# A mixer's output projection made head by head inside the loop of heads

## What was changed

The output projection of head `g = i-2` is made in pass `i`, which makes the loop one pass longer. Each head's 128 rows of the weight are fetched to `wo_raw` and split by ScalarE and VectorE; the gated output of a head is split into `o_hi`/`o_lo`, which hold one head. Ten parts (8 output tiles of the 512 latent tokens, and 2 groups of 4 output tiles for the 128 context tokens) go through PSUM bank 7, which they share with the modulation blocks, and VectorE adds each part, times the gate, to `xT`. The last head's parts use six banks. The modulation blocks are placed elsewhere in the pass, and their columns are now copied out one block at a time by ScalarE. The 4 dense units are gone. Renamed semaphores are left out below.

```diff
+LAST_BANKS = (7, 2, 3, 4, 5, 6)
+OUTS = KT + 2
@@ SyncE
             for q in range(MOD_LATE):
...
+                if q % LATE_PER_HEAD == LATE_PER_HEAD - 1:
+                    h = q // LATE_PER_HEAD
...
+                    if h >= 2:
+                        sp.wait_ge(sem("wo_lo"), h - 1)
+                    sp.dma_start(wo_raw[:, h % 2, :], dn_w_out[0, h * P:(h + 1) * P, :]).then_inc(sem("wo_in"), 16)
@@ GpSimd
             def o_low(f):
                 need(pool, "ohi", f + 1)
-                pool.tensor_tensor(act_lo[:, f, :], of[:, :], act_hi[:, f, :].bitcast(F32), ALU.subtract)\
-                    .then_inc(sem("olo"), 1)
+                need(pool, "out_mm", OUTS * f)
+                pool.tensor_tensor(o_lo[:, :], of[:, :], o_hi[:, :].bitcast(F32), ALU.subtract).then_inc(sem("olo"), 1)
...
             heads()
-            pairs(2, U_DN_OUT, LATE_ON_SLOT)
@@ TensorE
+            def turn_late():
+
+                need(pe, "mp", made["turn"] + 1)
+                need(pe, "mod_kept", made["turn"])
+                for m in range(2):
+                    mm = pe.matmul(psum[:, 7, MOD_COL + 2 * m:MOD_COL + 2 * m + 2], mp[:, made["turn"] % 2, m * P:(m + 1) * P],
+                                   sel32[:, :], start=True, stop=True)
+                mm.then_inc(sem("mp_turned"), 1)
+                made["turn"] += 1
+
+            def mod_late(i):
+
+                need(pe, "out_evac", made["out"])
+                if i > 0:
+                    turn_late()
+                if i == LATE_PER_HEAD:
+                    return
...
+            def out_part(g, j):
+
+                need(pe, "mp", made["mod"])
+                need(pe, "mod_kept", made["turn"])
+                if g < H - 1:
+                    need(pe, "out_evac", made["out"])
+                else:
+                    need(pe, "out_evac", made["out"] - (min(j, len(LAST_BANKS) - 1)))
+                if j == 0:
+                    need(pe, "wo_lo", g + 1)
+                    need(pe, "olo", g + 1)
+                bank = 7 if g < H - 1 else LAST_BANKS[j % len(LAST_BANKS)]
+                span = slice(TC, T) if j < KT else slice(0, TC)
+                for i, m in enumerate((j,) if j < KT else range(4 * (j - KT), 4 * (j - KT) + 4)):
+                    out = psum[:, bank, :] if j < KT else psum[:, bank, i * P:(i + 1) * P]
+                    for n, (w, v) in enumerate(((wo_hi, o_hi), (wo_hi, o_lo), (wo_lo, o_hi))):
+                        mm = pe.matmul(out, w[:, g % 2, m * P:(m + 1) * P], v[:, span], start=(n == 0), stop=(n == 2))
+                mm.then_inc(sem("out_mm"), 1)
+                made["out"] += 1
@@ TensorE, heads(): the order in a pass
-                for i in range(-1, H + 1):
+                for i in range(-1, H + 2):
...
                     if more:
-                        mod_late(a, 0)
+                        mod_late(0)
                     if h:
                         scan_prompt_u(i)
-                    if more:
-                        turn_late(a, 0)
-                        mod_late(a, 1)
+                    if outs:
+                        out_part(g, 0)
+                    if more:
                         gram(a)
+                    if outs:
+                        out_part(g, 1)
                     if h:
                         scan_k(i, 0)
                     if more:
-                        turn_late(a, 1)
-                        mod_late(a, 2)
+                        mod_late(1)
                     if h:
                         scan_w(i, 0)
+                    if outs:
+                        out_part(g, 2)
                     if more:
                         key_sums(a)
+                    if outs:
+                        out_part(g, 3)
                     if h:
                         scan_u(i, 0)
+                    if more:
+                        mod_late(2)
+                    if h:
                         scan_k(i, 1)
-                    if more:
-                        turn_late(a, 2)
-                        mod_late(a, 3)
+                    if outs:
+                        out_part(g, 4)
+                    if more:
                         turn_values(a)
+                    if outs:
+                        out_part(g, 5)
                     if h:
                         scan_w(i, 1)
                     if more:
-                        turn_late(a, 3)
-                        mod_late(a, 4)
+                        mod_late(3)
+                    if outs:
+                        out_part(g, 6)
+                    if more:
                         turn_keys(a)
                         decay(a, 0)
+                    if outs:
+                        out_part(g, 7)
                     if h:
                         scan_u(i, 1)
                     if more:
+                        mod_late(4)
                         decay(a, 1)
                     if h:
                         scan_k(i, 2)
+                    if outs:
+                        out_part(g, 8)
                     if more:
                         queries(a)
-                        turn_late(a, 4)
                     if h:
                         scan_w(i, 2)
-                    if f >= 0:
+                    if outs:
+                        out_part(g, 9)
+                    if 0 <= f < H:
                         turn_output(a, f)
...
-            square_units(2, U_DN_OUT, act_hi, act_lo)
@@ VectorE
+            def wo_low(f):
+                need(dve, "wo_hi", f + 1)
+                need(dve, "out_mm", OUTS * (f - 1))
+                dve.tensor_tensor(wo_lo[:, f % 2, :], wo_raw[:, f % 2, :], wo_hi[:, f % 2, :].bitcast(F32), ALU.subtract)\
+                    .then_inc(sem("wo_lo"), 1)
+
+            def out_added(g, j):
+
+                need(dve, "mod_evac", 2)
+                need(dve, "out_mm", OUTS * g + j + 1)
+                bank = 7 if g < H - 1 else LAST_BANKS[j % len(LAST_BANKS)]
+                if j < KT:
+                    ins = dve.scalar_tensor_tensor(out=xT[:, j, TC:T], in0=psum[:, bank, :], scalar=mod[:, 16 + j, 1:2],
+                                                   in1=xT[:, j, TC:T], op0=ALU.mult, op1=ALU.add)
+                else:
+                    for i, m in enumerate(range(4 * (j - KT), 4 * (j - KT) + 4)):
+                        ins = dve.scalar_tensor_tensor(out=xT[:, m, 0:TC], in0=psum[:, bank, i * P:(i + 1) * P],
+                                                       scalar=mod[:, 16 + m, 0:1], in1=xT[:, m, 0:TC],
+                                                       op0=ALU.mult, op1=ALU.add)
+                ins.then_inc(sem("out_evac"), 1)
```

More of the change, by code:

```diff
@@ L30 @@
 U_DN_IN, N_DN_IN = 0, 16
[L31 to L35, removed]
+U_FFN, N_FFN = 16, 2
+U_SC_IN, N_SC_IN = 48, 12
+U_SC_OUT, N_SC_OUT = 60, 4
+U_MOE = 64
+OUTS = KT + 2
 PER_EXPERT = 16
@@ L210, in build @@
             mp = sb("mp", [P, 2, 256], F32, r2)
+        with ExitStack() as r6:
+            sb("r6_gap", [P, 6 * UNIT + 2 * KT * T], F32, r6)
+            wo_raw = sb("wo_raw", [P, 2, D], F32, r6)
+            o_hi = sb("o_hi", [P, T], F32R, r6)
+            o_lo = sb("o_lo", [P, T], F32R, r6)
+        with ExitStack() as r7:
+            sb("r7_gap", [P, 6 * UNIT + 2 * KT * T + FT * T], F32, r7)
+            wo_hi = sb("wo_hi", [P, 2, D], F32R, r7)
+            wo_lo = sb("wo_lo", [P, 2, D], F32R, r7)
         with ExitStack() as r3:
@@ L378, in _ @@
                 .then_inc(sem("y_stored"), 16)
-            sp.wait_ge(sem("split"), U_DN_OUT)
+            sp.wait_ge(sem("split"), N_DN_IN)
             for q in range(MOD_LATE):
@@ L385, in _ @@
                     .then_inc(sem(f"loaded{q % 2}"), 16)
-            pairs(2, lambda i, s: square_unit(dn_w_out[0], i * 2 + s, s), "split", U_DN_OUT,
-                  ("mod_used", 2 * MOD_FIRST + MOD_LATE))
+                if q % LATE_PER_HEAD == LATE_PER_HEAD - 1:
+                    h = q // LATE_PER_HEAD
+                    if h == 0:
+                        sp.wait_ge(sem("stored0"), 16 * 8)
+                        sp.wait_ge(sem("stored1"), 16 * 8)
+                    if h >= 2:
+                        sp.wait_ge(sem("wo_lo"), h - 1)
+                    sp.dma_start(wo_raw[:, h % 2, :], dn_w_out[0, h * P:(h + 1) * P, :]).then_inc(sem("wo_in"), 16)
+            sp.wait_ge(sem("mod_used"), 2 * MOD_FIRST + MOD_LATE)
             with sp.Fori(0, N_FFN) as e:
@@ L733, in turn_first @@
                     mm.then_inc(sem("turned"), 1)
-            def mod_late(a, i):
-                q = LATE_PER_HEAD * a + i
+            made = {"mod": 0, "turn": 0, "out": 0}
+            def turn_late():
[12 more added lines that the diff above has]
+                    return
+                q = made["mod"]
                 pe.wait_ge(sem(f"loaded{q % 2}"), 16 * (N_DN_IN + q // 2 + 1))
@@ L745, in mod_late @@
                 across_tiles(out, range(4, 8), w[:, 4:8, :], False, True).then_inc(sem("mod_used"), 1)
```

(105 more changed lines are left out.)

58 lines of the change are left out of this document (24 added, 34 removed).

## The program it belongs to

```python
def deltanet_mixer(x, w_in, ..., w_out, s0_f, s0_b, grid):
    proj = x @ w_in
    ...
    o_f, s_f = chunk_gated_delta(q, k, v, g[:, :, 0], beta[:, :, 0], s0_f)
    o_b, s_b = chunk_gated_delta(rev(q), rev(k), rev(v), rev(g[:, :, 1]), rev(beta[:, :, 1]), s0_b)
    o = o_f + rev(o_b)
    o = rmsnorm(o, norm_w) * jax.nn.silu(z)
    return o.reshape(b, n, LIN_V) @ w_out, s_f, s_b      # (n, 8*128) @ (1024, 1024)

        mod = jax.nn.silu(cond) @ p["mod_w"][i] + p["mod_b"][i]
        sh1, sc1, g1, sh2, sc2, g2 = jnp.split(mod[:, None, :], 6, axis=-1)
        ...
        x = x + g1 * y
        h = rmsnorm(x, p["norm_w"][i, 1]) * (1 + sc2) + sh2
```

## Baseline

| | |
|---|---|
| time, median of 3 | 2604.55 us (2602.78 to 2614.41) |
| the profiled execution | 2605.07 us, span 2603.3 us |
| granted TensorE clock, mean | 0.911 |
| TensorE matmul / weight load busy | 2253.2 us (87%) / 2050.1 us (79%) |
| VectorE / ScalarE / GpSimd busy | 1173.1 us (45%) / 958.9 us (37%) / 889.8 us (34%) |

### One profiled run, no edit

The page is one execution under the profiler, slowest core; times in us unless marked ns, Lnnn a source line. Parts: engine busy times, 40 slices in busy tenths (PEclk is TensorE's granted clock), DMA queues, the critical chain, the costliest instruction groups (busy, mean ns, idle before and its releaser), DMA issues.

```text
span 2603.3 us, 45166 instructions
## 1 busy us (share of the span) xinstructions
PE 2253.2 (87%) x17758; PEld 2050.1 (79%) x17758; DVE 1173.1 (45%) x1452; ACT 958.9 (37%) x1299; POOL 889.8 (34%) x389
## 2 busy tenths in 40 slices
PE   5999888888888786999999979777899999999992
PEld 3999767776777686999999979777778877887781
DVE  5000044444444414121111140625778877887886
ACT  3000133444444402110110020001677776777773
POOL 3665122222222362664655436342121111111111
PEclk8999778888888888999999989887899999999996
DMA  6334232333332021231222111233899999999996
GB/s 223 122 115 167 77 106 90 106 107 105 106 107 92 16 65 49 68 96 39 81 81 78 60 50 64 64 89 138 296 341 351 369 364 332 352 369 363 343 361 236
DMA packets 293497, 431.91 MB, mean 166 GB/s; under 512 B 15825, under 2 KB 192074, under 8 KB 293322
## 3 DMA queue, kind: packets, MB, share of 16 engines
q1 hardware_dynamic: 264682, 380.28, 42.3%
q10 hardware_dynamic: 25104, 36.96, 4.1%
q0 software_dynamic: 3600, 13.11, 1.4%
HBM read 406.11 MB, written 27.85 MB: 167 GB/s over the span
## 4 chain that ended last, share of the span: by engine, by line
PE 73%; DVE 8%; issue 8%; ACT 5%; POOL 4%; DMA 2%; DVEq 0%; SPq 0%; POOLq 0%; ACTq 0%
PE psum L695 35%; PE psum L1070 12%; PE psum L1089 7%; PE psum L836 6%; POOL m_lo L459 2%; PE psum L715 2%; DMA raw<-in_mod_w_dram 2%; DVE cy L1749 1%; PE psum L811 1%; ACT m_hi L1550 1%; PE psum L777 1%; PE psum L1129 1%; ACT gb L1294 1%; PE psum L920 1%; DVE hp L1627 1%
## 5 line engine op out<-in xcount | busy, mean ns | idle before, releaser
L459 DVE TENSOR_TENSOR m_lo<-m_raw,m_hi 128x2048 fp32r<-128x2048 f32 (+2 forms) x240 | 532.1, 2251 | 114.4 <-ACT m_hi L1550 113.2
L1550 ACT ACTIVATE m_hi<-m_raw 128x2048 fp32r<-128x2048 f32 (+1 forms) x254 | 444.0, 1769 | 64.5 <-PE psum L1070 47.3
L695 PE MATMUL psum<-a_hi,w_hi 128*128 128x320 f32 x1728 | 401.9, 314 | 61.3 <-DVE a_lo L1634 29.6
L517 POOL TENSOR_TENSOR w_hi<-raw,zero 128x2048 fp32r<-128x2048 f32 (+2 forms) x68 | 248.8, 3659 | 508.2 <-PE psum L695 396.7
L695 PE MATMUL psum<-a_lo,w_hi 128*128 128x320 f32 x1728 | 398.4, 312 | 0.0
L695 PE MATMUL psum<-a_hi,w_lo 128*128 128x320 f32 x1728 | 397.7, 312 | 0.0
L695 PEld LDWEIGHTS psum<-a_hi,w_hi 128*128 128x128 f32 x1728 | 291.9, 190 | 69.9 <-issue 38.8
L520 POOL TENSOR_TENSOR w_lo<-raw,w_hi 128x2048 fp32r<-128x2048 f32 (+2 forms) x68 | 329.5, 4846 | 5.3
L695 PEld LDWEIGHTS psum<-a_lo,w_hi 128*128 128x128 f32 x1728 | 293.5, 191 | 0.0
L695 PEld LDWEIGHTS psum<-a_hi,w_lo 128*128 128x128 f32 x1728 | 293.1, 190 | 0.0
L459 POOL TENSOR_TENSOR m_lo<-m_raw,m_hi 128x2048 fp32r<-128x2048 f32 x14 | 64.0, 4569 | 583.3 <-ACT m_hi L1550 583.3
(11 more groups left out here) (328 smaller groups left out, 3322.7 us busy)
## 6 DMA issues: line engine op xcount, KB each, us to landing
m_raw<-in_moe_w_dram SPq DMA_DIRECT2D x376, 512.0 KB, 6.3
m_raw<-in_moe_w_dram SPq DMA_DIRECT2D x112, 384.0 KB, 5.3
raw<-in_mod_w_dram SPq DMA_DIRECT2D x40, 1024.0 KB, 5.4
raw<-in_ffn_w_dram SPq DMA_DIRECT2D x44, 512.0 KB, 4.9
raw<-in_dn_w_in_dram SPq DMA_DIRECT2D x32, 512.0 KB, 4.7
raw<-in_sc_w_in_dram SPq DMA_DIRECT2D x24, 512.0 KB, 4.1
projected<-stage ACTq DMA_DIRECT2D x16, 640.0 KB, 3.1
mod_raw<-in_mod_w_dram SPq DMA_DIRECT2D x8, 1024.0 KB, 13.3
```

The costliest lines, as they stand in the source:

```text
L459: eng.tensor_tensor(m_lo[q][:, 0:n], m_raw[s][:, 0:n], m_hi[q][:, 0:n].bitcast(F32), ALU.subtract)\
L517: pool.tensor_tensor(w_hi[s][:, 0:cols], raw[s][:, 0:cols], zero[:, :].broadcast_to([P, cols]), ALU.add)\
L695: mm = pe.matmul(psum[:, 4 * s + 2 * m + a, 0:HALF], w[:, k, m, :], v[:, k, a * HALF:(a + 1) * HALF], start=(k == 0 and n == 0), stop=(k = ...
L1550: act.activation(m_hi[q][:, 0:n], m_raw[s][:, 0:n], ACT.Copy).then_inc(sem("m_high"), 1)
```

## A guess before measuring

It took a chain through all engines, not one engine, to bound the kernel. 898.7 + 32 + 10 + 2 + 18 + 5 + 10 = 976 against 983 us at the norm, 7 us gained: 2596 us, range 2572 to 2620 us.

## On the chip

Run time stayed within half a per cent, up by 0.3%.

| | before | after |
|---|---|---|
| time, median of 20 | 2606.72 us (2598.55 to 2614.41) | 2612.89 us (2611.15 to 2617.16) |
| span of the profiled execution | 2603.3 us | 2612.0 us |
| granted TensorE clock, mean | 0.911 | 0.917 |
| VectorE / ScalarE / GpSimd busy | 1173.1 / 958.9 / 889.8 us | 1231.7 / 967.8 / 854.9 us |

The ratio after to before is 1.003, 95% interval 1.0022 to 1.0039. The kernel became 0.3% slower, which is clear of the noise but small.

A forecast was written before the change was run, and what follows sets the result against it.

The forecast's parts named there:

- Removed: 66.5 us of split and dense matmuls: Behind the last head, 3.60 + 4.50 us of weight split and 58.41 us of 384 matmuls go away.
- A steady pass grows by 6.5 us: Head loop: a pass with all the added work gets 6.5 us longer, five of those 32 us.
- The work of a pass: 7.3 us of matmuls, some 7 us of additions: Added per head: TensorE matmuls of 7.3 us at 0.96 clock, and VectorE additions of some 7 us.
- some 9 us at the lower clock: Head loop: the added matmuls, 7.3 us at 0.96 clock, take some 9 us at the pass's lower clock.
- Only three of ten parts hide, some 3 us: Head loop: only the third, seventh and last parts fall into TensorE's waits and hide, about 3 us.
- The solve isn't touched: End of each pass: the solve of about 28 us stays as it was; the change acts in the other 42 us.
- The two first passes 2 us longer: Start of the head loop: the two first passes grow by 2 us together.
- The scan-only pass 10 us longer: The scan-only pass of the head loop gets 10 us longer.
- Ten parts through bank 7 in 18 us: Behind the scan: ten parts run one after the other through bank 7, taking 18 us.
- Turn, gate and split 5 us, the last projection 10 us: After the ten parts: the last head's turn, gate and split take 5 us, its projection through six banks 10 us.
- More granted clock in a busier pass: Head loop: a busier TensorE may be granted more clock, against the added work; no size given.
- The strongest way to the other side: Each pass grows by 10 us as bank round trips hold TensorE in order; end at 2615 us; no chance of its own.

## Looking back

### Why the prediction was wrong

Forecast were 2596 us and a gain of 7 us at the next norm. Measured were 2612.9 us, and a norm that begins 11.7 us later. The range up to 2620 us held the time, the direction was missed. Up to the norm the forecast added up to 976 us, and it took 996: 9 us more in the steady passes, 8 us more in the ten parts behind the scan, 2.5 us in the last head's projection and 1.9 us in the first passes.

**The main cause.** The dense block behind the loop is gone, worth 56.5 us between the last head's gated output and the norm. Two places paid it back: five steady passes grew by 41.0 us together, and the stretch from the last solve to the last head's gated output by 23.3 us. (The passes ahead of the first that makes parts added 3.9 us.)

In that stretch the cause is the single PSUM bank: each part waits until VectorE has emptied bank 7, and TensorE, kept waiting, falls to its lower clock (0.65 on the mean while the ten parts run). With the round trips and nearly all additions taken away the stretch took 36.4 us and not 58.0 (before: 34.7), and with three banks in turn and all work in place 37.1 us; the parts that had run at 0.65 then ran at 0.99 and 0.96.

A steady pass grew by 8.2 us, from two causes and a smaller third. The larger is the parts' matmuls in TensorE's queue, most of them outside any wait. With the repairs to ScalarE's queue made and nearly all trips and additions left out, a pass with parts took 73.7 us, and passes without parts 67.7 and 68.9 us: about 5 to 6 us for the matmuls, an estimate from unlike passes. The second is ScalarE's queue: the modulation copies were put ahead of the last head's squares and gate, and the weights' split ahead of the keys' activation. With both put elsewhere and no work removed the steady pass took 75.5 us and not 78.4, and the kernel 2593.8 us, 0.9966 of the kernel before. About half of these 2.9 us is there at the same granted clock (76.9 us at 0.91, where the changed kernel had 78.4 at 0.91); the other half came in passes granted 0.93 and 0.98. The third is the round trips and additions, 1.8 us of a pass (75.5 against 73.7 without them). The three add up to more than 8.2 us, because the passes without parts, granted 0.90 and 0.92, were themselves 1.3 to 2.5 us shorter than the 70.2 us of the kernel before, granted 0.83 to 0.90.

With the two moves and the three banks the kernel took 2572.0 us, 0.988 of the kernel before. So making the projection inside the loop does gain; the order of ScalarE and the one bank lost it.

Point by point:

- *Removed: 66.5 us of split and dense matmuls.* Right. It was 915.07 to 981.8 us, and nothing of it is left.
- *A steady pass grows by 6.5 us.* It grew by 8.2 us (70.2 to 78.4), 9 us over five passes. This is the first step that failed, and it failed by what it left out: it costed TensorE and VectorE only, and took the new order of ScalarE to be free. ScalarE was idle for 8.82 us ahead of a modulation copy, and behind it the values, ready at 712.1, waited until 714.77. With ScalarE's old order alone the pass took 76.7 us; with the split moved too, 76.9 us at the clock of the changed kernel, which is a growth of 6.7 us.
- *The work of a pass: 7.3 us of matmuls, some 7 us of additions.* Right in size. TensorE's busy time in a pass rose by 7.7 us (59.0 to 66.8), VectorE's by 7.9 us with the split of the weights in it. The "some 9 us at the lower clock" is high: 7.3 us at 0.96 are 8.3 us at 0.84.
- *Only three of ten parts hide, some 3 us.* Somewhat high, and an estimate at best: by the passes above 1.3 to 2.5 us of the 7.3 hid.
- *The solve isn't touched.* Nearly right: from its first matmul to its end it took 26.5 us and not 25.7. Its first two groups of matmuls took 1.63 and 2.12 us and not 1.38 and 1.62.
- *The two first passes 2 us longer.* All three passes ahead of the first that makes parts grew by 3.9 us together. The third alone grew by 2.6 us, and with ScalarE's old order alone it was back at 70.8 us, at a clock of 0.90 and not 0.86.
- *The scan-only pass 10 us longer.* Right in size. From the last solve to the first of the ten serial parts it was 29.9 us, against 20.6 us from the last solve to the scan's end before.
- *Ten parts through bank 7 in 18 us.* It took 26.1 us (952.8 to 978.9). This is the second step that failed, by nearly as much as the first: the term was mis-sized. A part of 512 columns was 1.94 us while the clock was high and 2.62 us after it fell, and the forecast had no clock in it; the first eight took 19.1 us, and would have taken 15.5 us at 1.94 us each.
- *Turn, gate and split 5 us, the last projection 10 us.* They took 4.5 and 12.5 us; the second ran at a clock of 0.71 together with what frames it.
- *More granted clock in a busier pass.* It came out: 0.91 against 0.83 to 0.90. It softens the growth and can't be told apart from it in one run.
- *The strongest way to the other side: 10 us a pass by the bank's round trips, 2615 us.* The time was near the measured one, the reason was wrong for the pass: with the trips and nearly all additions taken away the pass still took 77.0 us of 78.4. It was right for the stretch behind the loop.

### What to carry to other kernels

Work moved into a loop whose engines hand over to each other all the time is paid on every queue that it touches, not only on the one that does most of it: before adding up busy times, list for each engine what now stands ahead of what, and look for a step that waits for a late producer while ready steps stand behind it. Where an accumulator is emptied by another engine, one bank costs the time of both engines one after the other (0.94 and 1.00 us for a part here), and the waits can cost clock as well (2.62 us for the same part after it fell); use a second and third bank from the moment that they are free. And place copies and splits that nobody waits for soon in an idle stretch: two such moves were worth 0.6% here.

### What the runs showed of the hardware

The granted clock moves with small changes of a kernel, and so hides what an edit does. With two of three of the parts' matmuls left out the steady passes were granted 0.83 to 0.87 and took 75.8 to 81.1 us; with all of them 0.91 and 78.4 us. It isn't set by the amount of work alone. With the same instructions in each pass, passes of one execution took 72.9 us at 0.98 and 76.9 us at 0.91. And two steps moved in the queues of ScalarE and VectorE took a pass with the same 935 matmul records from 0.86 to 0.92, and from 73.4 to 67.7 us. An experiment in a loop that isn't dense has to be read with the clock beside it, also one that takes nothing away.
